# The last half block of the memory keys behind the first key tile, tables in two loads, log sums in two rounded parts

### What does this kernel compute?

```python
log_a = jax.nn.log_sigmoid((g_lr @ w_gate + b_gate).astype(jnp.float32)) / GLA_GATE_TAU
bcum = jnp.cumsum(to_chunks(log_a, GLA_HEADS, GLA_DK), axis=3)
...
k, v = jnp.split(mem_n @ w_kv, 2, axis=-1)          # mem_n: 256 x 1024, w_kv: 1024 x 2048
k = k.reshape(B, M, XATTN_HEADS, XATTN_DH)
s = jnp.einsum('bshd,bmhd->bhsm', q, k).astype(jnp.float32) * (XATTN_DH ** -0.5)
```

### Which lines change?

The split of unit `U_MK + 3` moves behind the first two key tiles on ScalarE and VectorE; the splits of `U_MK + 1` and `U_MK + 2` each move behind one step of the mixer. TensorE waits for each unit where it first uses it. The tables come in two loads, the rotation table comes later. The sums of log gates of tiles 5 to 7 are made by two float32r products of a rounded part and a rest, which VectorE makes, instead of one float32 product.

```diff
-            sp.dma_start(tables[:, :], consts_in[:, C_TABLES:NCONST]).then_inc(tables_loaded, 16)
-            sp.dma_start(rope_t[:, :, :, :], rope_in).then_inc(tables_loaded, 16)
+            sp.dma_start(tables[:, 0:C_DM - C_TABLES], consts_in[:, C_TABLES:C_DM]).then_inc(tables_loaded, 16)
             for n in range(3, XT_SLOTS + 1):
                 load_rows(n - 1)
                 load_xt(n)
+                if n == 3:
+                    sp.dma_start(rope_t[:, :, :, :], rope_in).then_inc(tables_loaded, 16)
...
+            sp.wait_ge(tables_loaded, 32)
+            sp.dma_start(tables[:, C_DM - C_TABLES:NCONST - C_TABLES], consts_in[:, C_DM:NCONST]).then_inc(tables_loaded, 16)
             for u in range(U_Q + PRE - XT_SLOTS, U_MK + 1):
                 load_unit(u)
...
+                row_norm(n + 1)
                 if n == 1:
                     xt_hi_of(3)
-                row_norm(n + 1)
...
             state_of(0, 0)
+            split_to(U_MK + 1)
+            values_of(1, 5)
             split_to(U_MK + 2)
-            values_of(1, 5)
             state_of(1, 2)
-            split_to(U_MK + 4)
+            split_to(U_MK + 3)
...
             mk_hi_of(1)
+            split_to(U_MK + 4)
             head_norm(1)
...
+                if n > SPLIT_GATES:
+                    dve.wait_ge(la_ready, n + 1)
+                    dve.wait_ge(e_done, n - 1)
+                    chain.done(V.tensor_copy(la_parts[:, 0, :], la_of(n)))
+                    V.tensor_tensor(la_parts[:, 1, :], la_of(n), la_parts[:, 0, :].bitcast(F32), ALU.subtract).then_inc(la_split, 1)
...
+                V.tensor_copy(later[:, :], mixer_table(C_SUF, P))
...
-                if n == 1:
-                    dve.wait_ge(tables_loaded, 32)
-                if n == 2:
-                    decayed_keys(0)
                 if n >= 1:
                     log_gate(n - 1)
+                if n == 1:
+                    decayed_keys(0)
                 if n == 2:
+                    dve.wait_ge(tables_loaded, 32)
                     decayed_keys(1)
...
             dve.wait_ge(gla_q_ready, 1)
+            dve.wait_ge(tables_loaded, 48)
...
             first_state(0, 0)
+            lo_to(U_MK + 1)
+            second_state(0, 7)
             lo_to(U_MK + 2)
-            second_state(0, 7)
             first_state(1, 2)
             second_state(1, 4)
-            lo_to(U_MK + 4)
+            lo_to(U_MK + 3)
...
             mk_low(1)
+            lo_to(U_MK + 4)
             head_out(1)
...
-                last = T.matmul(dst, mixer_table(C_SUF, P), la_of(n), start=True, stop=n == 1)
+                if n > SPLIT_GATES:
+                    pe.wait_ge(la_split, n - SPLIT_GATES)
+                    T.matmul(dst, later[:, :], la_parts[:, 0, :], start=True, stop=False)
+                    T.matmul(dst, later[:, :], la_parts[:, 1, :], start=False, stop=False)
+                else:
+                    last = T.matmul(dst, mixer_table(C_SUF, P), la_of(n), start=True, stop=n == 1)
...
+                    if o % 4 == 0 and kt % HALF_KT == 0:
+                        unit_ready(u)
...
-            for u in (U_MK, U_MK + 1):
-                unit_ready(u)
             memory_keys(0)
...
-            for u in (U_MK + 2, U_MK + 3):
-                unit_ready(u)
             memory_keys(4)
```

More of the change, by code:

```diff
@@ L261, in build @@
             la_sum = sb("la_sum", [P, 2, GK_COLS], F32, r3)
+            la_parts = sb("la_parts", [P, 2, GK_COLS], F32R, r3)
+            later = sb("later", [P, P], F32R, r3)
             ee = sb("ee", [P, 2, GK_COLS], F32, r3)
@@ L326, in build @@
         la_ready = sem("la_ready")
+        la_split = sem("la_split")
         la_sum_ready = sem("la_sum_ready")
@@ L363, in build @@
         centred = sem("centred")
-        o_sq_ready = sem("o_sq_ready")
         o_rstd_ready = sem("o_rstd_ready")
```

### Where does the old version spend its time?

The page is one execution under the profiler, slowest core; times in us unless marked ns, Lnnn a source line. Parts: engine busy times, 40 slices in busy tenths (PEclk is TensorE's granted clock), DMA queues, the critical chain, the costliest instruction groups (busy, mean ns, idle before and its releaser), DMA issues.

```text
span 349.8 us, 4896 instructions; the slowest of 8 cores (344.2 to 349.8 us)
## 1 busy us (share of the span) xinstructions
PE 335.4 (96%) x1892; PEld 287.6 (82%) x1892; DVE 258.5 (74%) x317; ACT 233.2 (67%) x332; POOL 9.7 (3%) x11
## 2 busy tenths in 40 slices
PE   6799999999999999996999999999999999999993
PEld 6799989997888888895998888887778888888882
DVE  1545899777769973986689468596897997887743
ACT  3577877876278745356778095757689977797713
POOL 0000000000000016200000000000000000000000
PEclk9999999999999999999899999999999999999999
DMA  6999995338730012559597949948999999999301
GB/s 136 312 323 323 312 290 164 122 120 226 256 120 1 3 19 103 177 172 322 184 342 241 316 172 320 352 169 258 305 332 338 348 340 338 343 335 358 131 1 60
DMA packets 13527, 79.43 MB, mean 227 GB/s; under 512 B 1632, under 2 KB 1856, under 8 KB 5440
## 3 DMA queue, kind: packets, MB, share of 16 engines
q1 hardware_dynamic: 13360, 79.10, 68.4%
q10 hardware_dynamic: 144, 0.02, 0.0%
HBM read 78.59 MB, written 0.52 MB: 226 GB/s over the span
## 4 chain that ended last, share of the span: by engine, by line
PE 91%; DMA 5%; ACT 1%; DVE 1%; issue 0%; SPq 0%; DVEq 0%; ACTq 0%
PE ps L1482 28%; PE ps L1484 27%; PE ps L1483 27%; PE ps L1656 3%; DMA w_raw<-wk_in 3%; PE ps L1688 2%; DMA w_raw<-w_in 2%; PE ps L1545 1%; ACT w_parts L633 1%; PE ps L1549 1%; PE ps L1533 1%; DVE w_parts L1042 1%; PE ps L1709 0%; PE ps L1502 0%; PE ps L1696 0%
## 5 line engine op out<-in xcount | busy, mean ns | idle before, releaser
L633 ACT ACTIVATE w_parts<-w_raw 128x2048 fp32r<-128x2048 f32 x40 | 75.5, 1906 | 10.1 <-DMA w_raw<-w_in 10.0
L1042 DVE TENSOR_TENSOR w_parts<-w_raw,w_parts 128x2048 fp32r<-128x2048 f32 x24 | 54.7, 2288 | 9.0 <-ACT w_parts L633 8.9
L1482 PE MATMUL ps<-w_parts,a_hi 128*128 128x512 f32 (+2 forms) x144 | 56.2, 390 | 3.9 <-DVE w_parts L1160 3.8
L1483 PE MATMUL ps<-w_parts,a_hi 128*128 128x512 f32 (+2 forms) x136 | 52.0, 382 | 0.0
L633 ACT ACTIVATE w_hi<-w_raw 128x2048 fp32r<-128x2048 f32 x22 | 41.6, 1909 | 0.5 <-DMA w_raw<-w_in 0.5
L1483 PE MATMUL ps<-w_raw_lo,a_hi 128*128 128x512 f32 x96 | 37.6, 392 | 0.0
L1484 PE MATMUL ps<-w_parts,own_x_lo 128*128 128x512 f32 (+1 forms) x96 | 36.2, 377 | 0.0
L1482 PE MATMUL ps<-w_hi,a_hi 128*128 128x512 f32 x88 | 35.3, 401 | 0.2
L1482 PEld LDWEIGHTS ps<-w_parts,a_hi 128*128 128x128 f32 x144 | 27.1, 188 | 10.1 <-issue 3.2
L1042 DVE TENSOR_TENSOR w_raw_lo<-w_raw,w_parts 128x2048 fp32r<-128x2048 f32 x15 | 33.8, 2284 | 1.5 <-ACT w_parts L633 1.5
L1482 PE MATMUL ps<-w_parts,xt_hi 128*128 128x272 f32 x112 | 33.7, 301 | 0.0
(11 more groups left out here) (228 smaller groups left out, 717.9 us busy)
## 6 DMA issues: line engine op xcount, KB each, us to landing
w_raw<-w_in SPq DMA_DIRECT2D x62, 1024.0 KB, 11.4
xt_raw<-xt_in SPq DMA_DIRECT2D x7, 512.0 KB, 7.3
xr_raw<-xr_in SPq DMA_DIRECT2D x7, 512.0 KB, 11.2
w_raw<-wk_in SPq DMA_DIRECT2D x3, 528.0 KB, 11.2
mem_raw<-mem_in SPq DMA_DIRECT2D x1, 1024.0 KB, 6.0
w_raw<-wk_in SPq DMA_DIRECT2D x2, 264.0 KB, 7.5
own_x<-xt_in SPq DMA_DIRECT2D x2, 256.0 KB, 6.2
h<-x_in SPq DMA_DIRECT2D x1, 512.0 KB, 12.0
```

Of the source, the lines that this page charges most:

```text
L633: return A.activation(dst, src, ACT.Copy, scale=scale)
L1042: V.tensor_tensor(lo_of(u), raw_of(u), hi_of(u).bitcast(F32), ALU.subtract).then_inc(w_lo_ready, 1)
L1482: T.matmul(dst, a_hi, b_hi, start=start, stop=False)
L1483: T.matmul(dst, a_hi, b_lo, start=False, stop=False)
```

### How long did it take before?

| what | before |
|---|---|
| time, median of 3 runs | 351.64 us (350.77 to 390.47) |
| the profiled execution: its time, the span of its slowest core (core 0) | 351.65 us, 349.8 us |
| spans of cores 0 to 7 | 349.8, 345.0, 344.2, 348.3, 347.9, 344.5, 345.6, 348.1 us |
| TensorE's wait for the low part of a memory key tile, cores 0 to 7 | 3.2, 0.2, none, 2.4, 2.6, 0.2, 0.6, 2.5 us |
| busy on core 0: TensorE, VectorE, ScalarE | 335.4 (96%), 258.5 (74%), 233.2 (67%) us |
| chain that ended last: TensorE, DMA, ScalarE, VectorE | 91%, 5%, 1%, 1% |

### Faster or slower?

The kernel now needs 1.2% less time.

| | before | changed |
|---|---|---|
| median time | 351.31 us (4 runs) | 346.88 us (346.77 to 348.59, 4 runs) |
| ratio of the times, 95% interval | | 0.988 (0.9853 to 0.9906) |
| profiled execution: time, span of its slowest core | 351.65, 349.8 us (core 0) | 348.59, 346.8 us (core 7) |
| spans of cores 0 to 7, profiled execution | 349.8, 345.0, 344.2, 348.3, 347.9, 344.5, 345.6, 348.1 us | 344.9, 342.4, 342.4, 344.8, 343.1, 342.6, 343.5, 346.8 us |
| busy on core 0 before, core 7 after: TensorE | 335.4 us (96%) | 335.7 us (97%) |

The change made the kernel faster by 1.2%, about 4.1 us. One of the four runs before, 390.47 us, and single runs in the experiments fell in a slower state of the chip, and the ratios leave them out; without it the median before is 350.99 us.

What follows compares the result with a forecast made beforehand. TensorE bounds nearly everywhere; core 0 gains 3.2 + 1.6 = 4.8 us, log sums 0.6 us on every core; slowest core near 344.6 us plus 1.85 us gives about 346.5 us. Predicted 346.7 us, 345.2 to 349.5 us 8 times in 10.

Steps and rivals of the forecast that it cites:

- The cause: Ahead of the third key tile on core 0: TensorE idle 3.17 us, held only by the order on ScalarE and VectorE.
- No new wait at the late unit: At key tile 4: VectorE done with the unit at about 165.3 us, TensorE there at about 167.3 us, no wait.
- The strongest way to the other side: Late unit holds key tile 4 by some 3 us, clock falls there instead; time stays at 351 us or just above.
- The lower clock behind the hole: Behind core 0's hole: clock 0.68 for 2 us and 0.50 for 2 us, against 1.00 before; 1.6 us more lost.
- The log sums: Two float32r products for one float32 product save 0.2 us, on three tiles 0.6 us on every core.
- the floor: Cores 1, 2 and 5, almost without the hole, already end at 344.2 to 345.0 us; slowest core then near 344.6 us.

### Why was the prediction right, and where a step of it missed?

**The cause.** The prediction said that TensorE stood still ahead of the third memory key tile (on core 0 a hole of 3.17 us) only because ScalarE and VectorE take their work in the order of issue: both stood at the split of a unit that had not landed, and behind it stood the two short operations that free the first key tile. That holds. With the split of that one unit moved and nothing else, the kernel took 348.0 us against 351.1 (ratio 0.9889, against 0.988 for the whole change); with everything but that move it took 350.3 us (0.9975). So the order of that one split is the main cause of the gain. In the trace before, ScalarE's copy of the first key tile began at 161.02 us, right behind the split that had waited for the landing, though TensorE had finished that tile at about 155.8 us. The rows, core 0 (start us, us, engine, line, instruction):

```profile
155.55 0.28 PE L1484 MATMUL ps<-mem_hi,w_parts 128*128 128x256 f32 x1
...
161.02 0.37 ACT L633 ACTIVATE mk_hi<-ps 128x256 fp32r<-128x256 f32 x1
```

The Trainium skill, "TensorE: Matmul & The Clock Gate", section "Architectural detail: the array is 16× 32×32, not 1× 128×128", says that ScalarE and VectorE work their queues strictly in order; this trace agrees, by those 5.2 us.

**No new wait at the late unit.** The prediction had the low part of the unit that is now split later ready at about 165.3 us, and TensorE at key tile 4 (counted from 0), which uses it first, at about 167.3 us. Measured on core 0: 165.29 and 167.06 us, no wait. The strongest way to the other side, an idle stretch of TensorE that only moves to key tile 4, did not come.

**The lower clock behind the hole, put at 1.6 us on core 0.** The prediction added 1.6 us to core 0's hole of 3.17 us, for the lower granted clock behind it. The third key tile did go from 4.46 to 2.85 us there, but not by the clock alone. On cores 3, 4 and 7 of the profile before the clock stayed at 1.00 behind holes of 2.4 to 2.6 us, and this tile with the wait behind it still took 3.24 to 3.25 us, because VectorE's next short operations were late as well. So the clock cost about 1.2 us and VectorE's lateness 0.4 us; the sum was right on core 0, and cores 3, 4 and 7 lost 0.4 us and more beside the hole that the prediction left out. With the hole filled by products of no use the clock was 1.00 on all cores, but the time did not fall (350.98 us, ratio 0.9989, interval 0.9965 to 1.0013). The idle time is the main price; the clock's share of the median is not shown apart.

**The log sums, 0.6 us.** The prediction expected two products of rounded parts to save 0.2 us against one float32 product, on three tiles. The chain of core 0 gave 0.57 us. The Trainium skill, "FP8 and Floating Point Precision", section "TensorE Precision Notes", says that a true float32 product takes four passes through the array; the rows come near that, 0.43 us for a float32 product of 256 columns against 0.115 us for a float32r one, 3.7 times as long.

**The step that missed: the floor.** The prediction took cores 1, 2 and 5, almost without the hole, as the floor, 344.2 to 345.0 us less 0.6 us, and so the slowest core at 344.6 us. Its own rows did not give that: core 3, with 348.3 us less its hole of 2.4 us and 0.6 us, comes to 345.3 us, above this floor, or 347.2 us as a time.

Nor were these cores a floor. They ended at 342.4 to 342.6 us, 1.8 to 2.6 us sooner than before, and 0.8 to 0.9 us of that came from the late unit, which held them too: from the start of the second group of state products to the first turning of the mixer's output they took 20.35 to 20.48 us before and 19.57 us after, and 19.57 to 19.68 us with that one split moved and nothing else. On core 2 TensorE lost 0.35 us ahead of the third key tile and 0.43 us behind it, of which the list of waits names 0.16 us. The chain of core 2 in the trace before goes through that unit as well (start us, us, what):

```profile
149.94 4.71 DMA w_raw<-w_in
154.68 1.92 ACT w_parts L633
156.62 2.29 DVE w_parts L1042
158.94 0.42 DVE mk_lo L1335
...
162.22 0.40 DVE diag L1312 x2
162.67 0.71 PE ps L1769 x4
```

The slowest core ended at 344.9, 345.0, 345.1 and 346.8 us in the four runs. In the profiled run, the one with 346.8 us, it was set by something that the prediction did not have, the start of the kernel: cores 0, 3 and 7, whose granted clock fell to its lower level between 12 and 18 us, ended at 344.9, 344.8 and 346.8 us; the five that kept 1.00 there ended at 342.4 to 343.5 us. For the other three runs this is not shown.

The forecast of 346.7 us beside the measured 346.88 us is therefore in part luck. Had every core started as in the profile before, the measured gains, 3.05 us at the late unit and 0.57 us of log sums, would have brought core 3, then the slowest, to 344.7 us (an estimate): close to the predicted 344.6 us, but on a core that its own working put at 345.3 us, and with a gain at the late unit that it had put at 2.4 us.

### What carries over to other kernels?

Where an engine works in order, look at what stands behind an instruction that waits for a transfer: a short operation that frees a buffer for the busiest engine belongs ahead of a split that nobody needs yet. Ask of each wait not only which engine ended it but what that engine had been doing since its input was there. When all cores' lengths of one stage are compared, a wait that is spread in small pieces shows up that no list of waits names.

### What did the runs show of the hardware that was not expected?

**One core of each pair gets the unit late.** ScalarE's copy of the late unit, the last 1 MB of weights of the memory keys, started when it had landed. On cores 0 and 1 of the kernel before (ScalarE's timeline, each core from its own start):

```profile
159.20 1.91 ACT L633 ACTIVATE w_parts<-w_raw 128x2048 fp32r<-128x2048 f32 x1 [5.29 <-DMA w_raw<-w_in]
...
155.47 1.91 ACT L633 ACTIVATE w_parts<-w_raw 128x2048 fp32r<-128x2048 f32 x1 [2.32 <-DMA w_raw<-w_in]
```

On the pairs (2, 3), (4, 5) and (6, 7) it was 154.68 and 158.77, 158.53 and 155.04, 156.20 and 158.67 us; with the whole change but the move of that split it was again one core of each pair, 3.0 to 3.6 us after the other, and TensorE's long holes are on the late ones. Which of the two it is changes between kernels. The Trainium skill, "HBM Reference", section "Specifications (TRN2)", says that the two cores of a domain share its bandwidth; an uneven share over a few us would give this pattern, but no run here shows the sharing itself.

**A hole lowers the clock or it does not, and its length does not say which.** At the third memory key tile, behind idle times of 3.17 us (the kernel before) and of 3.25, 2.26 and 1.93 us (the changed kernel with that one split put back) the granted clock was at its lower level, 1.2 GHz, for some 3 us; behind 2.73 us in the latter and behind the 2.4 to 2.6 us of three cores of the former it stayed at 2.4 GHz. The start of the kernel shows the same: with only the late split moved, a wait of 2.38 us left core 1 at 1.00, and in the changed kernel one of 2.0 us was followed on core 3 by 0.86, 0.50 and 0.78 in the stretches of 2 us from 12 to 18 us.

**What is left of the spread over the cores is made at the start.** In the changed kernel's profile core 7 waited 3.5 us for its first key weights, and then ran at the lower level (its stretches of TensorE):

```profile
12.00:14.00 2.00, 0.95 (x4) 0.50 1.02 341
14.00:16.00 2.00, 2.00 (x12) 0.50 0.97 306
16.00:18.00 2.00, 2.00 (x11) 0.50 0.92 307
```

Core 2 waited 1.4 us and kept 1.00. The first log sum stands in the chains of cores 2 and 7 at

```profile
32.83 0.43 PE ps L1565 x2
...
37.17 0.43 PE ps L1565 x2
```

so core 7 was 4.3 us behind by then, and it ended 4.4 us behind (346.8 against 342.4 us).
